# Streaming three adaLN quantities through the second attention instead of the first, with paired scores in the first

**Trace summary.** The page is one execution under the profiler, slowest core; times in us unless marked ns, Lnnn a source line. Parts: engine busy times, 40 slices in busy tenths (PEclk is TensorE's granted clock), DMA queues, the critical chain, the costliest instruction groups (busy, mean ns, idle before and its releaser), DMA issues.

```text
span 1913.2 us, 27894 instructions
## 1 busy us (share of the span) xinstructions
PE 1744.6 (91%) x10166; PEld 1373.8 (72%) x10167; DVE 1168.9 (61%) x1530; ACT 992.5 (52%) x1415; POOL 144.2 (8%) x203
## 2 busy tenths in 40 slices
PE   3999899799999699988699899999999999999991
PEld 1767557688888588776688688777777777777770
DVE  1433444434442532665376576698989898898985
ACT  1531343433332433663166455577777777777771
POOL 3001000000000320520100000000000000000002
PEclk8998579899999899897599999999999999999996
DMA  9684375244444353213167758799999999999971
GB/s 303 218 298 155 127 249 196 79 128 125 121 122 132 111 143 123 47 42 127 51 224 262 259 197 275 256 356 341 336 322 337 323 344 325 344 335 329 332 254 40
DMA packets 186512, 415.71 MB, mean 217 GB/s; under 512 B 16737, under 2 KB 36281, under 8 KB 186401
## 3 DMA queue, kind: packets, MB, share of 16 engines
q1 hardware_dynamic: 176640, 394.31, 60.3%
q0 software_dynamic: 9760, 19.90, 3.7%
HBM read 413.45 MB, written 6.49 MB: 219 GB/s over the span
## 4 chain that ended last, share of the span: by engine, by line
PE 82%; DVE 8%; ACT 3%; DMA 3%; issue 3%; POOL 0%; DVEq 0%; ACTq 0%; POOLq 0%
PE ps L533 22%; PE ps L537 21%; PE ps L536 21%; PE ps L934 3%; PE ps L1308 2%; DVE wlo L506 2%; PE ps L1016 2%; PE ps L1048 2%; DMA rawb<-in_mod_w 2%; ACT whi L502 1%; PE ps L1256 1%; PE ps L1026 1%; PE ps L1327 1%; DVE acc L2201 1%; PE ps L1118 1%
## 5 line engine op out<-in xcount | busy, mean ns | idle before, releaser
L506 DVE TENSOR_TENSOR wlo<-rawb,whi 128x1024 fp32r<-128x1024 f32 x288 | 349.0, 1223 | 109.5 <-ACT whi L502 103.7
L502 ACT ACTIVATE whi<-rawb 128x1024 fp32r<-128x1024 f32 x288 | 304.7, 1061 | 139.6 <-PE ps L537 139.1
L483 DVE TENSOR_TENSOR wlo<-rawb,whi 128x1024 fp32r<-128x1024 f32 x128 | 160.7, 1258 | 288.6 <-ACT whi L478 288.4
L506 DVE TENSOR_TENSOR wlo<-rawx,whi 128x1024 fp32r<-128x1024 f32 x240 | 291.3, 1223 | 55.6 <-ACT whi L502 47.9
L502 ACT ACTIVATE whi<-rawx 128x1024 fp32r<-128x1024 f32 x240 | 254.9, 1062 | 112.8 <-PE ps L537 110.2
L533 PE MATMUL ps<-whi,eT_hi 128*128 128x512 f32 (+1 forms) x768 | 301.1, 392 | 4.1 <-issue 1.9
L478 ACT ACTIVATE whi<-rawb 128x1024 fp32r<-128x1024 f32 x128 | 135.4, 1059 | 307.8 <-PE ps L537 307.6
L537 PE MATMUL ps<-whi,eT_lo 128*128 128x512 f32 (+1 forms) x768 | 291.3, 379 | 0.0
L536 PE MATMUL ps<-wlo,eT_hi 128*128 128x512 f32 (+1 forms) x768 | 290.9, 379 | 0.0
L533 PE MATMUL ps<-whi,hT_hi 128*128 128x512 f32 (+1 forms) x672 | 262.0, 390 | 13.5 <-DVE hT_lo L1935 9.0
L536 PE MATMUL ps<-wlo,hT_hi 128*128 128x512 f32 (+1 forms) x672 | 257.7, 384 | 0.0
(11 more groups left out here) (320 smaller groups left out, 2167.7 us busy)
## 6 DMA issues: line engine op xcount, KB each, us to landing
rawb<-in_od_moe_w_gu SPq DMA_DIRECT2D x192, 512.0 KB, 5.5
rawx<-in_od_moe_w_gu SPq DMA_DIRECT2D x160, 512.0 KB, 5.6
rawb<-in_mod_w SPq DMA_DIRECT2D x96, 512.0 KB, 5.9
rawb<-in_od_moe_w_down SPq DMA_DIRECT2D x96, 512.0 KB, 5.1
rawx<-in_od_moe_w_down SPq DMA_DIRECT2D x80, 512.0 KB, 4.9
rawb<-in_ev_ffn_w_gu SPq DMA_DIRECT2D x44, 512.0 KB, 3.7
rawb<-in_od_w_qkv SPq DMA_DIRECT2D x24, 512.0 KB, 3.7
rawb<-in_ev_w_in SPq DMA_DIRECT2D x22, 512.0 KB, 4.7
```

What stands on the lines that cost most here:

```text
L483: nc.vector.tensor_tensor(wlo[:, r, :], rawb[:, slot_at("w", b), :], whi[:, r, :].bitcast(F32), ALU.subtract).then_inc(lo_done, 1)
L502: nc.scalar.activation(whi[:, moe_slot(i), :], moe_raw(j), ACT.Copy).then_inc(hi_done, 1)
L506: nc.vector.tensor_tensor(wlo[:, moe_slot(i), :], moe_raw(i % EB), whi[:, moe_slot(i), :].bitcast(F32), ALU.subtract).then_inc(lo_done, 1)
```

**Starting point.**

| | us |
|---|---|
| time, median of three runs | 1906.87 |
| the profiled execution: its time / its span | 1915.01 / 1913.2 |
| TensorE (PE) busy, matmuls | 1744.6 (91%) |
| VectorE (DVE) / ScalarE (ACT) busy | 1168.9 (61%) / 992.5 (52%) |
| first attention, from its first scores to its last values in the chain of waits | 219.70 to 300.77 |
| second attention, from its first scores after the first `prep` of 769.95 to its last values | 771.34 to 845.74 |

**Reference program.**

```python
def _adaln(cvec, w, b):
    m = (jax.nn.silu(cvec) @ w + b).reshape(-1, 1, 6 * D_MODEL)
    return jnp.split(m, 6, axis=-1)
...
        hp = _modulate(_rmsnorm(xp, norm1_g[i]), mp[0], mp[1])
...                                        # layer 0: window attention with 8 heads, and retention
...                                        # layer 1: neighbourhood attention with 16 heads
        xp = xp + mp[2] * op
        hp = _modulate(_rmsnorm(xp, norm2_g[i]), mp[3], mp[4])
...                                        # layer 0: dense SwiGLU; layer 1: top-2-of-8 expert SwiGLU
        xp = xp + mp[5] * fp
```

**Change tried.** The first attention keeps quantities 7 and 8, one block per step from n = 3 to 18. Quantities 9 to 11 go into the second attention, one block in every second step from n = 2 to 48, and the order of the loads follows. In the first attention the scores of the two heads of a pair are now issued back to back, as they already were in the second. In `prep` of the second attention (pairs 1 to 7) the transposes of the keys go to bank 5, as those of the queries do, with a wait for the copy of the keys in between; before, they had bank 4. The stores and waits that hang on quantities 9 to 11 move along.

```diff
-SEQ += [("m", _j) for _j in range(7 * KD, MODS * KD)] + [("w", _b) for _b in range(B_OUT0 + HL, B_MOE)]
+SEQ += [("m", _j) for _j in range(7 * KD, 9 * KD)] + [("w", _b) for _b in range(B_OUT0 + HL, B_OUT1 + HL)]
+SEQ += [("m", _j) for _j in range(9 * KD, MODS * KD)] + [("w", _b) for _b in range(B_OUT1 + HL, B_MOE)]
...
-MOD_IN_ATT = {n: (7 * KD + 2 * i, 7 * KD + 2 * i + 1) for i, n in
-              enumerate(n for s in range(2, 23, 5) for n in range(s, s + 4))}
+MOD_IN_ATT = ({3 + _i: 7 * KD + _i for _i in range(2 * KD)}, {2 + 2 * _i: 9 * KD + _i for _i in range(3 * KD)})
...
             def prep(lay, i):
-                kb, qb = (6, 7) if lay and i == 0 else (4, 5) if lay else (5, 5)
+                kb, qb = (6, 7) if lay and i == 0 else (5, 5)
...
                     mm.then_inc(at_trk, 1)
-                    if lay == 0:
+                    if lay == 0 or i:
                         pe.wait_ge(at_kT, ki + 1)
...
                 for n in range(N + 3):
-                    if n < N and (lay == 0 or n % 2 == 0):
+                    if n < N and n % 2 == 0:
                         scores(n)
-                        if lay:
-                            scores(n + 1)
+                        scores(n + 1)
...
-                    if lay == 0:
-                        for j in MOD_IN_ATT.get(n, ()):
-                            mod_mm(j)
+                    if n in MOD_IN_ATT[lay]:
+                        mod_mm(MOD_IN_ATT[lay][n])
...
             attention(0)
             pe.wait_ge(at_done, 12)
-            pe.wait_ge(mod_ev, MODS)
+            pe.wait_ge(mod_ev, 9)
...
             attention(1)
+            pe.wait_ge(mod_ev, MODS)
```

More of the change, by code:

```diff
@@ L746, in _ @@
                                    up[DH * u:DH * (u + 1), d, :, :]).then_inc(stored, 16)
-            for i in range(2, len(IN_ROWS)):
-                mod_store(i)
+            mod_store(2)
             norm_rows(2)
@@ L777, in _ @@
                     bias_load(i + 1)
+                if i in (5, 7):
+                    mod_store(i // 2 + 1)
                 pool.wait_ge(bm_in[i % 2], 128 * (i // 2 + 1))
@@ L785, in _ @@
             pool.dma_start(new_c_v[0, 0].rearrange("t h d -> t (h d)"), proj1[:, 0, 2 * C_W:]).then_inc(stored, 16)
+            mod_store(5)
             norm_rows(3)
@@ L1641, in attention @@
                         prep(lay, n // 6 + 1)
-                    if lay == 0 and n in MOD_IN_ATT and n % 5 == 0:
-                        mod_take(MOD_IN_ATT[n][1] // KD)
+                    if MOD_IN_ATT[lay].get(n, 0) % KD == KD - 1:
+                        mod_take(MOD_IN_ATT[lay][n] // KD)
             def retention():
@@ L2377, in _ @@
             split_rows(1)
-            dve.wait_ge(mod_out, 16 * len(IN_ROWS))
+            dve.wait_ge(mod_out, 16 * 3)
             dense(OUT_CH[0], n=0)
@@ L2398, in _ @@
             split_rows(3)
+            dve.wait_ge(mod_out, 16 * len(IN_ROWS))
             dense(OUT_CH[1], n=2)
```

**Outcome.** Change in run time: +0.93%.

The changed kernel takes 1.0093 times the time of before (95% interval 1.0071 to 1.0114): on 1906.87 us that is 17.7 us more (13.5 to 21.7), about 1924.6 us. The medians of the seventeen executions of each kernel are 1912.70 us before and 1932.89 us after. Single executions of one program spread: those of the changed kernel ran from 1915.91 us (mean granted clock 0.925) to 1943.63 us (0.910); before, sixteen ran from 1905.28 to 1922.62 us, and one took 5808.3 us, which no trace explains and on which nothing here rests. The profiled execution has a span of 1933.4 us against 1913.2 us.

A forecast was written before the change was run, and what follows sets the result against it. TensorE was taken as the busy engine in both attentions, with short softmax waits of VectorE and ScalarE on the path. About 23 us lost against 16 us gained made it 7 to 8 us slower: 1914.5 us, between 1897 and 1931.

The forecast's parts named there:

- the main cause: Prep of the second attention: with keys and queries in one bank, TensorE stands until ScalarE finishes kT; the larger loss term.
- the first attention: First attention: 24 of 40 blocks removed and paired scores, with VectorE's work per unit unchanged, gain about 16 us in all.
- The size of that wait: Prep of the second attention: next scores begin about 2.5 us later; seven such preps cost 14 to 18 us.
- The lower clock: If the new stalls also drop the clock, the kernel ends near 1930 us.
- The blocks in the second attention: Second attention: of 24 added blocks at 0.5 us, 12 us in all, 5 to 8 us lengthen it; the rest fits into waits.
- the 24 removed blocks: First attention: two blocks cost 1.00 us at full clock, 1.86 us at the lower; 24 are worth 12 to 22 us.
- what VectorE would hold back: First attention: VectorE's work per unit stays, so only about 16 us in all were counted as gained.
- the price of a pair: First attention: paired scores take 1.13 us for four wide records, some tenths less than two separate issues.

**Why the prediction was right, and where its parts were wrong.**

Forecast was 1914.5 us in a range of 1897 to 1931, slower; measured were 17.7 us more than before (13.5 to 21.7), about 1924.6 us. The direction and the range held, and the main cause was the forecast one. The loss is more than twice the forecast 7.6 us, and one part that came out near its figure, the first attention, did so by luck.

- **The main cause** of the slower time is the wait that the shared PSUM bank brings into the second attention: TensorE has to stand after the key transposes until ScalarE, behind an exponential, has copied the keys. Put into the kernel before by itself, without moving any block, it made the second attention 105.9 us long instead of 80.1 us and the kernel 1.0103 (1.0054 to 1.0152) times as long. Taken out of the path in the changed kernel, by issuing the query transposes one step later, it left a second attention of 85.9 us instead of 107.2 us and a time equal to before (0.9997, 0.997 to 1.0023).
- **The size of that wait** was forecast well for the standing and lacked the clock. Forecast were scores that begin 2.5 us later in each of seven preps, 14 to 18 us in all. With the wait alone, in one prep at the full clock, they began 2.77 us after the end of the key transposes (800.56 to 803.33) instead of 0.26 us, which is the 2.5 us forecast. A pair of heads at the full clock grew by less, from 8.86 to 10.81 us, and of TensorE's later waits for a copy of probabilities, 3.4 us in all before, the list of waits shows none any more. Seven times 1.95 us is an estimate of 13.7 us, yet the stretch lost 25.8 us. The rest is put down to the clock: its mean in the stretch went from 0.89 to 0.73, and with useless transposes that kept TensorE busy in the wait it was 0.98 and the stretch took 88.6 us, 17.3 us less than without them. The lower clock was named as a way to 1930 us, but kept out of the sum; it belonged in it. In the changed kernel the mean was 0.84, so it paid some of this, not all.
- **The blocks in the second attention** were forecast at 5 to 8 us. With the wait taken off the path, the stretch was 5.8 us longer than before with all 24 in it, and beside the wait only 1.3 us longer (107.2 against 105.9 us). Both figures hold a gain of the clock (0.96 against 0.89, and 0.84 against 0.73). At the full clock three blocks lengthened a pair by 1.28 us without the wait (8.86 to 10.14 us) and by 0.82 us beside it (10.81 to 11.63 us), for eight pairs an estimate of 10 and 7 us.
- **The first attention** gained 17.2 us where 16 us were forecast, but for another reason. The forecast credited the 24 removed blocks with 12 to 22 us before what VectorE would hold back, and the pairs with some tenths each; that the sum came near is luck. With the pairs alone and all 40 blocks left in place it took 67.6 us instead of 80.8 us: the pairs alone bring 13.2 us. Taking the blocks out on top of that added 4.0 us, not much more than the 2.5 us by which equal stretches differ; taking them out without the pairs was not tried. The step that failed is the price of a pair: it set four records of 1.13 us against two single scores whose price it did not read, where the trace of before had a single wide score at 0.91 us, and a pair took 0.92 us. The Trainium skill, TensorEngine Tiling (Array Packing), section Overview, gives up to twice the speed where a small dimension of at most 64 lets the array work as two tiles; these scores use 64 rows each, and 0.92 against two times 0.91 us agrees.
- **Why the blocks bring so little once they are gone**: with 24 fewer the first attention's mean clock was 0.71, with all 40 and the pairs 0.88. Around 272 to 276 us of the changed kernel TensorE was busy for 2.46 of 4 us and waited for VectorE for 1.7 us, and the clock was at 0.50 from 276 us on. That the clock is the reason is not shown: no run holds it up there.
- **What stays open**: the stretches of the two profiled executions sum to 27.1 - 17.2 + 2.0 = 11.9 us, the times to 17.7 us (13.5 to 21.7). One execution differs from another by more than that, with its clock (1915.91 us at 0.925, 1943.63 us at 0.910), so the rest can't be put to a line.

On why a wait was needed at all: the query transposes write columns of the bank that hold keys not yet copied, so without it they would overwrite them. The Trainium skill, PSUM — Partial Sum Buffer, section PSUM bank collisions raise a hardware error, says besides that the hardware does not arbitrate when two engines use one bank of the same partitions at once, so that they have to be ordered; no run here shows such a collision.

**What to carry to other kernels.**

When a buffer is given away to make room for moved work, price the wait that its sharing brings on the in-order engine that has to stand, and see what stands ahead of the releasing instruction on the other engine: here the wait for a copy of 0.57 us, which stands behind an exponential, cost more than the moved work (without the wait the second attention took 85.9 us, with it 107.2 us, before 80.1 us). Then add the clock: short standing of TensorE, repeated, can cost nearly as much again in the lower clock that follows, as in the trace of the wait alone (13.7 us at the full clock, 25.8 us in all). Before paying for such room, move the second user of the buffer one step later; that alone took the loss away.

**What the runs showed of the hardware that was not expected.**

- Twelve useless transposes in each of seven waits made a stretch 17.3 us shorter (88.6 against 105.9 us, one trace each): TensorE's mean clock there was 0.98 instead of 0.73, while a pair of heads at the full clock took the same time (10.83 and 10.81 us).
- Equal waits were not followed by equal clocks: of four waits of 2.3 us that began at the full clock, two were followed by about 0.5 and two by 1.00.
- Two 64-row matmuls, one for each head of a pair, took 0.92 us issued back to back, where one alone took 0.91 us.
- Executions of the changed kernel on its one core lay 1.4% apart (1915.91 to 1943.63 us), the shortest at a mean clock of 0.925, the longest at 0.910.
